# Two lanes of a chunked RWKV-7 recurrence, set half a chunk apart instead of in lockstep

### What does this kernel compute?

```python
def wkv7_scan(r, w, k, v, a, b):
    """RWKV-7 per-head state recurrence, state S (B, H, N_v, N_k):
    S_t = S_{t-1} diag(w_t) + (S_{t-1} a_t) b_t^T + v_t k_t^T ;  y_t = S_t r_t.
    Inputs (B, S, H, N) float32; returns (B, S, H, N)."""
    bsz, _, h, n = r.shape

    def step(state, inp):
        r_t, w_t, k_t, v_t, a_t, b_t = inp
        sa = jnp.einsum("bhvk,bhk->bhv", state, a_t)
        state = (state * w_t[:, :, None, :]
                 + sa[..., None] * b_t[:, :, None, :]
                 + v_t[..., None] * k_t[:, :, None, :])
        return state, jnp.einsum("bhvk,bhk->bhv", state, r_t)

    xs = tuple(jnp.moveaxis(t, 1, 0) for t in (r, w, k, v, a, b))
    s0 = jnp.zeros((bsz, h, n, n), jnp.float32)
    _, ys = lax.scan(step, s0, xs)
    return jnp.moveaxis(ys, 0, 1)

def rwkv7_branch(r, k, v, wd, ad, gd, ...):
    ...
    y = wkv7_scan(rh, wh, kh, vh, -kk, kk * ah)
    mu = jnp.mean(y, axis=-1, keepdims=True)
    var = jnp.mean(jnp.square(y - mu), axis=-1, keepdims=True)
    y = (y - mu) * lax.rsqrt(var + LN_X_EPS)
    ...
```

### What does the change do?

On TensorE the lanes take turns: u of one lane, then the update and the output of the other lane for the chunk before (or, for the first lane, of the same chunk), with the product of the state with AR of the lane whose u was just made put between the update (BKt) and the output (GT). VectorE and ScalarE follow the same order. The products themselves, their shapes and their number stay as they are.

```diff
@@ -753,6 +753,28 @@
             for f in fs:
                 pe.wait_ge(z_done, f + 1)
                 pe.wait_ge(wt_done, f + 1)
+
+            def values_and_output(n_, c):
+                f = fs[n_]
+                pe.wait_ge(u_a, chunk_count(f, c))
+                pe.wait_ge(u_v, chunk_count(f, c))
+                if c < NC - 1:
+                    for lo, hi in HH:
+                        ins = mm(bank[4 + n_][lo:hi, 0:L], BKt[n_][:, c, lo:hi], UV[n_][:, c, lo:hi])
+                    ins.then_inc(s_mm, 1)
+                if n_ + c:
+                    from_state(1 - n_, c + n_)
+                for h, (lo, hi) in enumerate(HH):
+                    ins = mm(bank[6 + n_][lo:hi, c * L:(c + 1) * L], UV[n_][:, c, lo:hi], GT[n_][:, c, h, L:2 * L],
+                             c == 0, c == NC - 1)
+                ins.then_inc(o_mm, 1)
+
+            def from_state(n_, c):
+                if 1 <= c < NC:
+                    for lo, hi in HH:
+                        mm(bank[6 + n_][lo:hi, c * L:(c + 1) * L], st[n_][c % 2][lo:hi, :], AR[n_][lo:hi, c, L:2 * L],
+                           False, False)
+
             for c in range(NC):
                 for n_, f in enumerate(fs):
                     u = [bank[2 + n_][lo:hi, 0:L] for lo, hi in HH]
@@ -763,22 +785,11 @@
                         for h, (lo, hi) in enumerate(HH):
                             ins = mm(u[h], WT[n_][lo:hi, c, :], st[n_][c % 2][lo:hi, :], False, True)
                     ins.then_inc(u_mm, 1)
-                if c:
-                    for n_, f in enumerate(fs):
-                        for lo, hi in HH:
-                            mm(bank[6 + n_][lo:hi, c * L:(c + 1) * L], st[n_][c % 2][lo:hi, :], AR[n_][lo:hi, c, L:2 * L],
-                               False, False)
-                for n_, f in enumerate(fs):
-                    pe.wait_ge(u_a, chunk_count(f, c))
-                    pe.wait_ge(u_v, chunk_count(f, c))
-                    if c < NC - 1:
-                        for lo, hi in HH:
-                            ins = mm(bank[4 + n_][lo:hi, 0:L], BKt[n_][:, c, lo:hi], UV[n_][:, c, lo:hi])
-                        ins.then_inc(s_mm, 1)
-                    for h, (lo, hi) in enumerate(HH):
-                        ins = mm(bank[6 + n_][lo:hi, c * L:(c + 1) * L], UV[n_][:, c, lo:hi], GT[n_][:, c, h, L:2 * L],
-                                 c == 0, c == NC - 1)
-                    ins.then_inc(o_mm, 1)
+                    if n_:
+                        values_and_output(0, c)
+                    elif c:
+                        values_and_output(1, c - 1)
+            values_and_output(1, NC - 1)
 
         for pair in range(FT // LANES):
             fs = range(LANES * pair, LANES * pair + LANES)
@@ -1225,8 +1236,7 @@
                 for n_, f in enumerate(fs):
                     ac.wait_ge(u_mm, chunk_count(f, c))
                     act(UV[n_][0:64, c, 0:64], bank[2 + n_][0:64, 0:L], ACT.Copy).then_inc(u_a, 1)
-                if 1 <= c < NC - 1:
-                    for n_, f in enumerate(fs):
+                    if 1 <= c < NC - 1:
                         ac.wait_ge(pb_done, 2 * f + 2)
                         ac.wait_ge(st_done, state_count(f, c - 1))
                         act(st_p[n_][:, :], st[n_][c % 2][:, :], ACT.Copy, scale=Pend[n_][:, c:c + 1]).then_inc(sp_done, 1)
@@ -1960,21 +1970,26 @@
                 front(f)
             levels(pair)
             p.steps(F_Z)
+
+            def state_made(n_, c):
+                f = fs[n_]
+                s, end_ = bank[4 + n_][:, 0:L], Pend[n_][:, c:c + 1]
+                ve.wait_ge(s_mm, state_count(f, c))
+                if c:
+                    ve.wait_ge(sp_done, LANES * (NC - 2) * pair + LANES * (c - 1) + n_ + 1)
+                    stt(st[n_][1 - c % 2][:, :], s, end_, st_p[n_][:, :], ALU.mult, ALU.add).then_inc(st_done, 1)
+                else:
+                    ve.wait_ge(pb_done, 2 * f + 2)
+                    ts(st[n_][1][:, :], s, end_, ALU.mult).then_inc(st_done, 1)
+
             for c in range(NC):
                 for n_, f in enumerate(fs):
                     ve.wait_ge(u_mm, chunk_count(f, c))
                     ve.tensor_copy(UV[n_][64:128, c, 64:128], bank[2 + n_][64:128, 0:L]).then_inc(u_v, 1)
-                if c == NC - 1:
-                    continue
-                for n_, f in enumerate(fs):
-                    s, end_ = bank[4 + n_][:, 0:L], Pend[n_][:, c:c + 1]
-                    ve.wait_ge(s_mm, state_count(f, c))
-                    if c:
-                        ve.wait_ge(sp_done, LANES * (NC - 2) * pair + LANES * (c - 1) + n_ + 1)
-                        stt(st[n_][1 - c % 2][:, :], s, end_, st_p[n_][:, :], ALU.mult, ALU.add).then_inc(st_done, 1)
-                    else:
-                        ve.wait_ge(pb_done, 2 * f + 2)
-                        ts(st[n_][1][:, :], s, end_, ALU.mult).then_inc(st_done, 1)
+                    if n_ == 0 and c:
+                        state_made(1, c - 1)
+                    if n_ and c < NC - 1:
+                        state_made(0, c)
             for n_, f in enumerate(fs):
                 ve.wait_ge(y1_done, f + 1)
                 tt(ysq[n_][:, :], y[f][:, :], y[f][:, :], ALU.mult).then_inc(ysq_done, 1)
```

### What did one profiled run look like?

How to read it: one execution, slowest core, us unless ns; L and a number is a source line. 1 busy time by engine, 2 the same in 40 slices (tenths; PEclk the granted TensorE clock), 3 DMA queues, 4 the chain that set the end, 5 groups by cost and what they waited for, 6 DMA issues and landing times.

```text
span 1363.2 us, 20615 instructions
## 1 busy us (share of the span) xinstructions
PE 1343.4 (99%) x8808; PEld 1095.9 (80%) x8808; DVE 843.8 (62%) x1123; ACT 488.7 (36%) x767; POOL 157.5 (12%) x169
## 2 busy tenths in 40 slices
PE   8999999999999999999999999999999999999998
PEld 6588988987888888898788888878877787788886
DVE  7367757765467555674665754555666446786654
ACT  6343163142253443444421322223344233444323
POOL 1014113230020110002110000000141211000000
PEclk9899999999999999999999999999999999999999
DMA  5111011024222333222355542222222433222252
GB/s 192 47 64 62 19 48 63 6 92 154 93 93 93 115 127 114 70 86 94 138 186 189 191 175 93 101 93 93 88 83 78 130 109 110 78 78 78 93 170 93
DMA packets 42988, 138.96 MB, mean 102 GB/s; under 512 B 4857, under 2 KB 8569, under 8 KB 42768
## 3 DMA queue, kind: packets, MB, share of 16 engines
q1 hardware_dynamic: 33984, 114.57, 24.5%
q0 software_dynamic: 4864, 17.47, 3.6%
q10 hardware_dynamic: 4048, 5.59, 1.2%
HBM read 131.85 MB, written 2.10 MB: 98 GB/s over the span
## 4 chain that ended last, share of the span: by engine, by line
PE 77%; issue 15%; DVE 3%; DMA 2%; ACT 2%; POOL 1%; ACTq 0%; POOLq 0%; DVEq 0%
PE bank L497 76%; PE bank L500 2%; DMA w_raw<-panels 1%; POOL acc L1417 1%; DVE w_lo L1613 1%; DMA xT<-x 1%; DVE tmp L1613 0%; ACT w_hi L1004 0%; DVE opA_lo L1621 0%; ACT scores L1004 0%; ACT opB_hi L1004 0%; DVE scores L1613 0%; DVE tmp L1621 0%; ACT work L1004 0%; DVE P L1771 0%
## 5 line engine op out<-in xcount | busy, mean ns | idle before, releaser
L1613 DVE TENSOR_TENSOR w_lo<-w_raw,w_hi 128x1024 fp32r<-128x1024 f32 (+1 forms) x209 | 268.0, 1282 | 332.2 <-ACT w_hi L1004 331.7
L497 PE MATMUL bank<-opA_hi,w_hi 128*128 128x512 f32 x984 | 397.1, 404 | 8.6 <-DVE opA_lo L1621 2.4
L497 PE MATMUL bank<-opA_hi,w_lo 128*128 128x512 f32 x984 | 389.1, 395 | 0.0
L497 PE MATMUL bank<-opA_lo,w_hi 128*128 128x512 f32 x984 | 387.7, 395 | 0.0
L1004 ACT ACTIVATE w_hi<-w_raw 128x1024 fp32r<-128x1024 f32 (+1 forms) x209 | 220.1, 1053 | 345.7 <-DMA w_raw<-panels 345.6
L497 PEld LDWEIGHTS bank<-opA_hi,w_hi 128*128 128x128 f32 x984 | 185.0, 188 | 60.8 <-issue 10.1
L497 PEld LDWEIGHTS bank<-opA_hi,w_lo 128*128 128x128 f32 x984 | 184.8, 188 | 44.5
L497 PEld LDWEIGHTS bank<-opA_lo,w_hi 128*128 128x128 f32 x984 | 185.0, 188 | 43.7 <-issue 2.2
L497 PE MATMUL bank<-opB_hi,w_hi 128*128 128x512 f32 x464 | 185.5, 400 | 0.3 <-DVE w_lo L1613 0.3
L497 PE MATMUL bank<-opB_hi,w_lo 128*128 128x512 f32 x464 | 184.0, 396 | 0.0
L497 PE MATMUL bank<-opB_lo,w_hi 128*128 128x512 f32 x464 | 184.0, 396 | 0.0
(11 more groups left out here) (341 smaller groups left out, 1645.5 us busy)
## 6 DMA issues: line engine op xcount, KB each, us to landing
w_raw<-panels SPq DMA_DIRECT2D x208, 512.0 KB, 3.2
ada_w<-ada POOLq DMA_DIRECT2D x24, 512.0 KB, 4.3
xT<-x ACTq DMA_DIRECT2D x1, 2048.0 KB, 12.1
x_tokens<-x_blocks SPq DMA_DIRECT2D x16, 128.0 KB, 3.8
out<-x_tokens SPq DMA_DIRECT2D x8, 256.0 KB, 2.0
memT<-mem ACTq DMA_DIRECT2D x1, 1024.0 KB, 5.6
w_again<-panels POOLq DMA_DIRECT2D x2, 512.0 KB, 5.0
rotated_q<-P POOLq DMA_DIRECT2D x4, 256.0 KB, 5.3
```

The source lines that it names most:

```text
L497: return pe.matmul(o, lhsT, rhs, start=start, stop=stop, skip_group_check=True)
L1613: return ve.tensor_tensor(o, a, b, op)
```

### How long did it take before?

| what | before |
|---|---|
| time, median of 3 | 1364.71 us |
| the profiled execution: time, span | 1364.56 us, 1363.2 us |
| TensorE busy over the span | 1343.4 us (99%) |
| granted TensorE clock over the span | 0.995 |
| stretch 164.40 to 176.00 us (first pair's chain): TensorE, VectorE, ScalarE busy | 11.08, 7.36, 5.93 us of 11.60 |
| stretch 272.50 to 284.00 us (second pair's chain): TensorE, VectorE, ScalarE busy | 11.31, 7.00, 6.32 us of 11.50 |
| granted clock in both stretches | 1.00 |
| chain that ended last, from 164.93 us on | TensorE's products alone, 12.22 us |

### What was expected?

TensorE was taken to bound the chain. Six chunks at +0.62 us and about +0.7 for the lanes' ends gave +4.4 us per chain, +8.8 in two: 1373.5 us, 1369.5 to 1378.0 in 8 of 10 cases.

### What happened to the run time?

Run time went up by 0.94%.

The kernel with the lanes half a chunk apart takes 1376.89 us (median of four runs, 1375.77 to 1377.47), the kernel before, run beside it, 1363.73 us (1361.63 to 1366.83): 13.2 us slower. The ratio over these runs is 1.0094, 95% interval 1.0072 to 1.0115 (the two medians alone give 1.0097).

What follows compares the result with a forecast made beforehand.

Steps and rivals of the forecast that it cites:

- the reason given: In the chain TensorE has least slack and sets the end; no panel step covers it, so added time reaches the kernel.
- The price of a change of rows: On TensorE, each switch between 64 and 128 rows costs about 0.11 us; eight with ten groups at 0.125 give 2.13 us.
- the forecast's own sum for the kernel before: Lockstep chunk on TensorE: ten groups and two changes make 1.47 to 1.5 us, so the lockstep already fills TensorE.
- Six chunks at +0.62 us: From a chain's first WT to its last, six chunks each grow by 0.62 us, part of +4.4 us per chain.
- the half chunk by which the lanes end apart: At each chain's end, the lanes finishing half a chunk apart add about 0.7 us, part of +4.4 us per chain.
- The forecast's second sum: TensorE's queue: BKt to WT 0.79 us, the other lane's BKt 0.24 later; a half at least 1.03, a chunk 2.06.
- The way to no slowdown: Gaps are copy waits; the offset frees about 0.1 us in each of fourteen chunks: 1363.3 us; chance within 0.3% 0.10, faster 0.03.

### Why was the prediction right, and where its size was off?

The change made the kernel slower by 13.2 us (1363.73 to 1376.89 us), and the main cause is that it makes TensorE change between products of 64 and of 128 rows eight times a chunk instead of twice. (The products of u, XT and WT, and the state's product with AR have 64 rows; the update BKt and the output GT have 128.) A chunk of both lanes took 1.51 us before and 2.34 after, the two chains of chunks together 11.64 us longer. Two further kernels show it, run beside the kernel before, which took 1366.83 us there. With the half chunk kept and only the AR products moved behind GT, four changes a chunk, a chunk took 1.96 us and the kernel 1372.94 us; there the loop through the state already set the chunk. With the old lockstep kept and the same products ordered so that they change eight times, a chunk took 2.70 us and the kernel 1383.13 us; 0.24 us of that chunk goes to a wait for copies (of u to UV) that the AR products had covered before, and 0.12 comes from AR products issued in two parts.

- The direction was right, and the 1376.89 us lie in the range of 1369.5 to 1378.0 around the 1373.5 us that were forecast. It was right for the reason given: nothing but the lanes' own products stands in TensorE's queue during the chain, so each chunk's loss arrives at the end of the kernel. In the kernel after the copies were ready about 0.8 us before their BKt and the state 0.29 us before its WT, and the panel products behind the chain follow directly, so nothing was given back.
- The price of a change of rows was the term that was too small: 0.11 us was forecast, about 0.14 was measured, 2.34 us a chunk instead of 2.13. The 0.11 counted only the distance up to the first step after a change. That step itself then takes 0.14 to 0.17 us to the next one, where later steps take 0.12, and this belongs to the price. It could have been seen before: the forecast's own sum for the kernel before, ten steps and two changes, gave 1.47 us where 1.51 was measured. Over six chunks and two chains the 0.21 us a chunk make 2.5 us.
- Six chunks at +0.62 us and 0.7 us for the half chunk by which the lanes end apart were forecast for each chain, +4.4 us. The 0.7 came without a working. The first chain grew by 5.69, the second by 5.95, and 0.91 of each lies at the end, 0.2 more than the 0.7. These 0.4 us and the 2.5 above fill the gap between the 8.8 us forecast for both chains and the 11.64 measured; the other 1.4 us of the profiled executions lies outside the chains and is not explained.
- The forecast's second sum, that one lane's BKt stands behind the other lane's WT in the queue and so a chunk takes at least 2.06 us, seemed to confirm the 2.13. It did not: it did not bind in the kernel after, and that the two came out close was a coincidence. The bound came to light when changes were taken out. With AR behind GT the state's loop set the 1.96 us, and with AR ahead of the other lane's BKt, at the same four changes, 2.20 us.
- The way to no slowdown, that the gaps between products are waits for the copies, which the offset would free, fell: in the kernel after the gaps stand at AR and GT, which wait for nothing new, and 0.26 us is also what these steps take in lockstep.

What the half chunk was worth can be seen too. In lockstep with AR moved between BKt and GT TensorE waits 0.19 us for a copy before each BKt of the first lane; half a chunk apart no BKt waits for one, past the first of the chain. But before the change the AR products already stood in that wait, so there was next to nothing to gain, and each half brings a change to 64 rows and one back: four changes are the fewest for this order, against two.

One thing stays open. That the cost hangs on the number of rows, and not on something else that goes with it, rests on the agreement of the steps: every one between 64 and 128 rows shows it, and steps to another bank, weight or lane at the same height do not. A chain with all products of 64 rows was not tried.

### What carries over to other kernels?

When two short dependent loops share TensorE, group their products by tile height (64 or 128 rows) first and interleave the lanes inside a group; half a period of offset can win no more than the time that the engine is idle in lockstep, and here that was 0.04 us a chunk at most by the forecast's own sum. Price a change of height over a whole run of products, from the period, not from one gap. Ahead of an offset, follow one lane's loop through the other lane's place in the in-order queue, since twice that half is a floor that no freed engine time lowers.

### What did the runs show of the hardware?

A step alone between two changes of rows takes 0.26 us whether it has four instructions or two (the AR products of the lockstep kernel with eight changes a chunk stood there both ways). So splitting a step into smaller ones between products of the other height saves nothing: per change about 0.14 us on top of the 0.12 of a step of four, and for a step alone 0.25 to 0.27 in all, never less, in these runs. Busy time hides it: TensorE is busy 17.36 of the 18.15 us of the first chain after the change and 11.70 of 12.46 before, with the same products in both.
